# Moving the first weight split of a feed-forward layer from tile 1 of the pooling stage to tiles 5 to 7

## The chip, the cores and the metric

The kernel runs on all 8 cores of one Trainium2 chip. Each core computes its own share of the output and no core waits for another inside the kernel. The metric is the device time of one execution in microseconds, that of the slowest core. The kernel is written instruction by instruction for each engine, with semaphores; each engine works through its own queue in the order in which the program writes it.

## The reference

One inference step of a two-layer decoder trunk for a prompt (1024 tokens and 16 meta tokens) and for 8 samples of 8 new tokens each. Layer 0 mixes by pooling, layer 1 by latent attention; each is followed by a SwiGLU feed-forward part, and after each of the four parts comes a layer norm:

```python
for i in range(DEPTH):                      # DEPTH = 2
    if i == 0:
        mix = pool_mixer(h, ...)            # trailing means of 2, 4, 8, 16 rows, minus the row, times pool_w, pool_scale
    else:
        mix = mla_out(attention(mla_project(h, ...)), w_uv, w_o)
    h = layer_norm(ALPHA * h + mix, ln_g[i, 0], ln_b[i, 0])
    h = layer_norm(ALPHA * h + (silu(h @ w_gate) * (h @ w_up)) @ w_down, ln_g[i, 1], ln_b[i, 1])
```

D_MODEL is 1024, D_FF is 2816, all inputs are float32. Besides the outputs of the trunk the step returns the new pooling state and the new latent rows of the attention cache.

## The kernel before

Each core has the whole prompt as eight tiles of 128 rows (its own tile first) and a ninth, the tail, with its sample's 8 new rows and the 16 meta rows. XR holds the rows, 128 partitions x 9 tiles x 1024. Products of the first feed-forward part are made of fp32r numbers: each operand is split into a high part (rounded) and a low part (the difference), and `split_product` (lines 427 to 429) sums high x high, low x high and high x low.

The **pooling stage** goes over the tiles t = 0 to 8 in every engine's queue:
- TensorE: `pool_windows(t)` (line 477) makes the pooled columns by a banded matrix, `mix(t)` (line 492) multiplies them by pool_w, and `turn0(t - 3)` (line 434) transposes the finished tile t - 3.
- ScalarE: `normalise(t - 1)` (line 950), `std(t)` (line 944), `pool_copy(t + 2)` (line 931 with PLT), and from t = 3 `high0(t - 3)`, which rounds the transposed tile into XH.
- VectorE: adds the mix to ALPHA times XR (line 1266), takes mean and variance (lines 1215, 1217), adds the 16 carried rows in `pool_halo(t + 2)` (line 1249), takes XL = tile - XH in `low0(t - 3)` (line 1254), and makes the scales (lines 1221, 1227). The tail's gain and bias are VectorE's too (lines 1273 and 1285).
- GpSimd: `gain_bias(t)`, two operations on the normalised tile (lines 1613 and 1615); TensorE's `turn0(t)` waits for them.

The **first feed-forward part** has 22 chunks n of 128 hidden columns. For each, `gate_up(n, j)` runs over three thirds j of the tokens, first 24 matmuls of gate, then 24 of up. Its weights come into RAWG (two chunks, gate m = 0 and up m = 1) by DMA from SP's queue; ScalarE rounds them into WGH (`split_gate_up`, line 931), GpSimd takes WGL = RAWG - WGH (`gate_up_low`, line 1619). TensorE waits for the count gu_low at gate's first matmul and again at up's first. SP loads chunk n + 1 into RAWG once gu_low says that chunk n is split, and then, at n = 1, the weights w_dkv. In the first chunk, transposes of tiles 6, 7 and 8 stand between the matmuls, the first of them in the middle of the up half of j = 0.

In the kernel before, the split of chunk 0 stands at tile 1, in ScalarE's loop and in GpSimd's. Behind its loop GpSimd computes page indices (lines 1642 and 1644), which are used much later.

Of the kernel before, what the change touches and what calls it, by code (L numbers as in the profile page):

```python
# [77 lines left out]
def rows(t):  # L78
    return P if t < TAILSLOT else TAIL


def cols(t):
    return slice(t * P, t * P + rows(t))
# [7 lines left out]
def norms(q):  # L91

    return sum(1 for k in range(q + 1) if k not in VECTOR_NORMS)
# [7 lines left out]
def hybrid_trunk(nc, a):  # L101
    ctx = ExitStack()
    with ctx:
# [128 lines left out]
        def chunked(b, r):  # L232

            return ps[:, b:b + 2, :].rearrange("p a (c n) -> p (a c) n", n=P)[:, :, 0:r]
# [692 lines left out]
        def _(act):  # L927
            S = UNITS.index("S")

            def copy(out, in_, scale=1.0):  # L930
                return act.activation(out, in_, ACT.Copy, scale=scale)  # L931

            def pool_copy(t):

                r, b = rows(t), band_bank(t)
                act.wait_ge(pool_mm, t + 2 if t >= 1 else 1)
                if t >= 2:
                    act.wait_ge(mix_mm, t - 1)
                lo = CARRY if t < TAILSLOT else 0
                copy(PLT[:, t % 2, :, lo:r], chunked(b, P)[:, :, lo:r]).then_inc(pool_ev_act, 1)  # L940

            def std(q, r):
                act.wait_ge(mean_var, q + 1)
                act.activation(SD[0:r, q:q + 1], MV[0:r, q, 1:2], ACT.Sqrt, bias=EPS[0:r, :]).then_inc(deviation, 1)

            def normalise(q, t):

                r = rows(t)
                act.wait_ge(shift, norms(q))
                act.activation(XR[0:r, t, :], XR[0:r, t, :], ACT.Identity, bias=NM[0:r, q:q + 1], scale=RS[0:r, q:q + 1]  # L950
                               ).then_inc(normed, 1)

            def high0(t):
                act.wait_ge(turned, t + 1)
                copy(XH[:, :, cols(t)], chunked(6, rows(t))).then_inc(high_t, 1)

            def split_gate_up(n, m):

                act.wait_ge(gu_in[m], 16 * (n + 1))
                if n >= 1:  # L960
                    act.wait_ge((gate_mm, up_mm)[m], 3 * n)
                    act.wait_ge(gu_low, 2 * (n - 1) + m + 1)
                copy(WGH[:, m], RAWG[:, m]).then_inc(gu_high, 1)
# [25 lines left out]
            for t in range(NT + LAG0):  # L989
                if 1 <= t <= NT and t - 1 not in VECTOR_NORMS:  # L990
                    normalise(t - 1, t - 1)
                if t < NT:
                    std(t, rows(t))
                if t + 2 < NT:
                    pool_copy(t + 2)
                if t == 1:
                    split_gate_up(0, 0)
                    split_gate_up(0, 1)
                if LAG0 <= t < NT:
                    high0(t - LAG0)  # L1000

            for n in range(NF):
                for j in range(3):
# [180 lines left out]
            def column_norm(k):  # L1184
                _, _, bias, out = LN_PARTS[k]
                for half in (0, 1):
                    part = slice(4 * half, 4 * half + 4)
                    act.wait_ge(centred, 2 * k + half + 1)
                    act.activation(SQR[:, part], YT[:, part], ACT.Square).then_inc(squared, 1)
                act.wait_ge(ln_var, k + 1)  # L1190
                act.activation(RN[:], ps[:, LN_BANKS[k][1], 0:NQ], ACT.Sqrt, bias=EPS[:], scale=1.0 / D).then_inc(ln_sd, 1)
                for c in range(DC):
                    act.wait_ge(ln_scaled, DC * k + c + 1)
                    act.activation(out[:, c], YT[:, c], ACT.Identity, bias=bias[:, c:c + 1]).then_inc(ln_shifted, 1)  # L1194
# [10 lines left out]
        def _(dve):  # L1205
# [366 lines left out]
            def column_norm(k):  # L1572
                before, gain, _, _ = LN_PARTS[k]
                for g, (lo, n) in enumerate(GROUPS):
                    part = slice(lo, lo + n)
                    if k == 0:
                        dve.wait_ge(o_mm, g + 1)
                    else:
                        dve.wait_ge(down1, NF + g)
                    dve.scalar_tensor_tensor(YT[:, part], before[:, part], ALPHA, three(4 * k + g, n), ALU.mult, ALU.add  # L1580
                                             ).then_inc(residual, 1)
                dve.wait_ge(residual, 3 * k + 3)
                dve.wait_ge(ln_mean, k + 1)
                mean = ps[:, LN_BANKS[k][0], 0:NQ].unsqueeze(1).broadcast_to([P, 4, NQ])
                for half in (0, 1):
                    part = slice(4 * half, 4 * half + 4)
                    dve.scalar_tensor_tensor(YT[:, part], mean, -1.0 / D, YT[:, part], ALU.mult, ALU.add).then_inc(centred, 1)
                dve.wait_ge(ln_sd, k + 1)
                dve.reciprocal(RN[:], RN[:]).then_inc(ln_inv, 1)
                dve.wait_ge(ln_inv, k + 1)  # L1590
                dve.wait_ge(squared, 2 * k + 2)
                dve.wait_ge(centred, 2 * k + 2)
                for c in range(DC):
                    dve.scalar_tensor_tensor(YT[:, c], YT[:, c], gain[:, c:c + 1], RN[:], ALU.mult, ALU.mult
                                             ).then_inc(ln_scaled, 1)
# [12 lines left out]
        def _(pool):  # L1608
            def gain_bias(t, r, q, counts, before):

                row = XR[0:r, t, :]
                pool.wait_ge(normed, norms(q))
                pool.tensor_tensor(row, row, GB[0:r, 0, :], ALU.mult).then_inc(counts, 1)
                pool.wait_ge(counts, before + 1)
                pool.tensor_tensor(row, row, GB[0:r, 1, :], ALU.add).then_inc(counts, 1)

            def gate_up_low(n, m):
                pool.wait_ge(gu_high, 2 * n + m + 1)
                pool.tensor_tensor(WGL[:, m], RAWG[:, m], WGH[:, m].bitcast(F32), ALU.subtract).then_inc(gu_low, 1)  # L1619
# [14 lines left out]
            for t in range(NT):  # L1634
                if t not in VECTOR_NORMS:
                    gain_bias(t, rows(t), t, gained, 2 * norms(t) - 2)
                if t == 1:
                    gate_up_low(0, 0)
                    gate_up_low(0, 1)

            pool.wait_ge(page_at, 32)
            pool.tensor_scalar(IDX[:], PTB[:], PAGE, None, ALU.mult).then_inc(page_at, 1)
# [29 lines left out]
            for i in range(NT):  # L1672
                t = LN1_ORDER[i]
# [152 lines left out]
```

## Time and profile before

| | us |
|---|---|
| median of 3 runs | 1187.25 (1186.0, 1187.25, 1199.98) |
| profiled execution | 1184.61 |
| its span, slowest core (core 2) | 1182.8 |
| spans of the cores | 1180.0 to 1182.8 |
| TensorE busy in core 2 | 1153.7 |
| VectorE, GpSimd, ScalarE busy | 468.6, 287.2, 229.1 |

A span goes from a core's first instruction to its last; the profiled execution's own time is 1.8 us more. The granted clock of TensorE was 0.995 to 0.997 of full speed (2.4 GHz) in the mean. Times in the rows are microseconds from the core's start unless marked ns. An idle time in brackets is that of the engine before the instruction, and the arrow names what ended it.

### The profile page before, as it was taken

To read this page: it belongs to the slowest core of one execution; us is meant where nothing else is said; L and a number is where in the kernel's file an instruction comes from. 1 tells how busy PE (TensorE), PEld (TensorE's weight loads), DVE (VectorE), ACT (ScalarE), POOL (GpSimd) and SP (SyncE) were. 2 spreads that over 40 slices of the span, in tenths; PEclk is the share of its full clock that TensorE was granted. 3 is DMA by queue.
4 is the path that set the end of the run, shared out by engine and by line. 5 is a ranking of instruction groups with operands and counts; after the bars stand their busy time and mean duration, and the time that the engine had idled before them with its cause. 6 is when DMAs were issued, how large, how long until landed. Compare 5 with 4: busy or idle time off the path is not lost.

```text
span 1182.8 us, 17046 instructions; the slowest of 8 cores (1180.0 to 1182.8 us)
## 1 busy us (share of the span) xinstructions
PE 1153.7 (98%) x7203; PEld 1059.5 (90%) x7203; DVE 468.6 (40%) x854; ACT 229.1 (19%) x386; POOL 287.2 (24%) x213
## 2 busy tenths in 40 slices
PE   8999999999999999999999999999999899989997
PEld 7889999999999999999999999999699778989996
DVE  3561455523744422444432344442865422220002
ACT  2541111121111101111101111111264432120002
POOL 1773333123333213332312333222523000000000
PEclk9999999999999999999999999999999999999999
DMA  8410111100111110111110011111700500399810
GB/s 260 137 45 1 54 54 54 54 22 33 55 54 54 54 54 2 54 54 54 54 54 21 34 54 54 54 54 44 232 8 10 178 1 1 112 331 346 315 73 19
DMA packets 21232, 94.54 MB, mean 80 GB/s; under 512 B 3996, under 2 KB 5188, under 8 KB 17572
## 3 DMA queue, kind: packets, MB, share of 16 engines
q1 hardware_dynamic: 20772, 92.14, 23.3%
q8 instruction: 57, 0.93, 0.3%
q0 software_dynamic: 384, 1.31, 0.3%
q14 instruction: 19, 0.16, 0.0%
HBM read 92.69 MB, written 0.87 MB: 79 GB/s over the span
## 4 chain that ended last, share of the span: by engine, by line
PE 92%; DVE 2%; SPq 2%; DMA 1%; ACT 1%; issue 1%; POOL 0%; ACTq 0%; DVEq 0%
PE ps L427 24%; PE ps L429 23%; PE ps L428 23%; PE ps L902 7%; PE ps L912 3%; SPq L314 2%; DMA RAWG<-w_gate_up 1%; PE ps L492 1%; PE ps L844 1%; PE ps L554 1%; PE ps L434 1%; PE ps L783 1%; PE ps L672 1%; PE ps L619 1%; DVE XR L1327 0%
## 5 line engine op out<-in xcount | busy, mean ns | idle before, releaser
L427 PE MATMUL ps<-XH,WGH 128*128 128x350 f32 (+1 forms) x1056 | 341.2, 323 | 0.3 <-POOL WGL L1619 0.3
L429 PE MATMUL ps<-XH,WGL 128*128 128x350 f32 (+1 forms) x1056 | 340.2, 322 | 0.0
L428 PE MATMUL ps<-XL,WGH 128*128 128x350 f32 (+1 forms) x1056 | 340.0, 322 | 0.0
L1327 DVE SCALAR_TENSOR_TENSOR XR<-XR,ps 128x512 f32<-128x512 f32 x352 | 241.0, 687 | 6.9 <-PE ps L429 1.4
L1301 DVE TENSOR_TENSOR HF<-SG,ps 128x350 f32<-128x350 f32 (+1 forms) x66 | 34.3, 519 | 424.2 <-PE ps L429 413.1
L427 PEld LDWEIGHTS ps<-XH,WGH 128*128 128x128 f32 x1056 | 198.4, 188 | 1.8 <-issue 0.5
L429 PEld LDWEIGHTS ps<-XH,WGL 128*128 128x128 f32 x1056 | 199.2, 189 | 0.0
L428 PEld LDWEIGHTS ps<-XL,WGH 128*128 128x128 f32 x1056 | 198.4, 188 | 0.8
L1619 POOL TENSOR_TENSOR WGL<-RAWG,WGH 128x1024 fp32r<-128x1024 f32 x44 | 106.2, 2415 | 268.9 <-ACT WGH L931 268.9
L427 PE MATMUL ps<-WDH,HH 128*128 128x512 f32 x336 | 134.6, 401 | 0.0
L429 PE MATMUL ps<-WDH,HL 128*128 128x512 f32 x336 | 133.1, 396 | 0.0
L428 PE MATMUL ps<-WDL,HH 128*128 128x512 f32 x336 | 132.4, 394 | 0.0
L1629 POOL TENSOR_TENSOR HL<-HF,HH 128x350 fp32r<-128x350 f32 (+1 forms) x66 | 57.7, 874 | 265.0 <-DVE HH L1305 265.0
L980 ACT ACTIVATE SG<-ps 128x350 f32<-128x350 f32 (+1 forms) x66 | 30.5, 462 | 363.9 <-PE ps L429 363.9
L902 PE MATMUL ps<-XQ,RING 128*128 128x136 f32 x704 | 86.7, 282 | 2.4 <-ACT XQ L1194 2.4
L902 PEld LDWEIGHTS ps<-XQ,RING 128*128 128x128 f32 x704 | 84.8, 193 | 2.6 <-issue 2.6
L931 ACT ACTIVATE WGH<-RAWG 128x1024 fp32r<-128x1024 f32 x44 | 46.7, 1061 | 207.9 <-DMA RAWG<-w_gate_up 205.1
L427 PEld LDWEIGHTS ps<-WDH,HH 128*128 128x128 f32 x336 | 63.2, 188 | 22.4 <-issue 8.6
L429 PEld LDWEIGHTS ps<-WDH,HL 128*128 128x128 f32 x336 | 63.1, 188 | 14.9
L428 PEld LDWEIGHTS ps<-WDL,HH 128*128 128x128 f32 x336 | 63.1, 188 | 14.5
L1623 POOL TENSOR_TENSOR WDL<-RAWD,WDH 128x1024 fp32r<-128x1024 f32 x21 | 51.2, 2437 | 1.3 <-ACT WDH L931 0.8
L1603 DVE TENSOR_TENSOR H<-SGL,ps 128x136 f32<-128x136 f32 x22 | 6.5, 297 | 113.1 <-PE ps L902 113.1
(229 smaller groups left out, 1203.4 us busy)
## 6 DMA issues: line engine op xcount, KB each, us to landing
RING<-w_ffn SPq DMA_DIRECT2D x22, 1536.0 KB, 13.3
RAWG<-w_gate_up SPq DMA_DIRECT2D x44, 512.0 KB, 5.7
RAWD<-w_down SPq DMA_DIRECT2D x22, 512.0 KB, 4.0
XR<-x_tiles SPq DMA_DIRECT2D x8, 512.0 KB, 15.5
WO<-w_o SPq DMA_DIRECT2D x8, 512.0 KB, 11.8
WDQ<-w_dq SPq DMA_DIRECT2D x1, 2048.0 KB, 11.6
WUQN<-w_uq_nope SPq DMA_DIRECT2D x1, 2048.0 KB
WKRAW<-w_dkv SPq DMA_DIRECT2D x1, 1280.0 KB, 5.4
```

The costliest lines, as they stand in the source:

```text
L427: pe.matmul(out, w[0], x[0], start=start, stop=False)
L428: pe.matmul(out, w[0], x[1], start=False, stop=False)
L429: return pe.matmul(out, w[1], x[0], start=False, stop=stop)
L902: ins = pe.matmul(ps[:, 2 * m + n % 2, 0:NQ], w[:, DC * m + c, :], XQ2[:, c, :], start=(c == 0), stop=(c == DC - 1))
L912: ins = pe.matmul(ps[:, 4 + b, at:at + NQ], w[:, 2 * DC + o, :], H1[:, n % 2, :], start=(n == 0 and at == 0), stop=(n == NF - 1 and (at == ...
L931: return act.activation(out, in_, ACT.Copy, scale=scale)
L980: act.activation(SG[:, i % 2, 0:w], ps[:, i % 2, 0:w], ACT.Silu).then_inc(silu_done, 1)
L1301: dve.tensor_tensor(HF[:, q, 0:w], SG[:, q, 0:w], ps[:, 2 + q, 0:w], ALU.mult).then_inc(hid, 1)
L1327: dve.scalar_tensor_tensor(XR[:, t, ds], XR[:, t, ds], ALPHA if n == 0 else 1.0, ps[:, b + half, :], ALU.mult, ALU.add).then_inc(added, 1)
L1619: pool.tensor_tensor(WGL[:, m], RAWG[:, m], WGH[:, m].bitcast(F32), ALU.subtract).then_inc(gu_low, 1)
L1623: pool.tensor_tensor(DOWN_LOW[n], RAWD[:], DOWN_HIGH[n].bitcast(F32), ALU.subtract).then_inc(dn_low, 1)
L1629: pool.tensor_tensor(HL[:, n % 2, lo:hi], HF[:, i % 2, 0:hi - lo], HH[:, n % 2, lo:hi].bitcast(F32), ALU.subtract).then_inc(hid_low, 1)
```

## The change

The first split of the weights moves. ScalarE rounds the gate chunk at the end of tile 5 and the up chunk at the end of tile 6, each behind `high0`; GpSimd takes the gate chunk's low part after tile 6's gain and bias, and the up chunk's after tile 7's. No instruction is added or removed, and the DMA of the weights is issued where it was.

```diff
@@ ScalarE, pooling stage
                 if t + 2 < NT:
                     pool_copy(t + 2)
-                if t == 1:
-                    split_gate_up(0, 0)
-                    split_gate_up(0, 1)
                 if LAG0 <= t < NT:
                     high0(t - LAG0)
+                if t in (5, 6):
+                    split_gate_up(0, t - 5)
@@ GpSimd, pooling stage
             for t in range(NT):
                 if t not in VECTOR_NORMS:
                     gain_bias(t, rows(t), t, gained, 2 * norms(t) - 2)
-                if t == 1:
-                    gate_up_low(0, 0)
-                    gate_up_low(0, 1)
+                if t in (6, 7):
+                    gate_up_low(0, t - 6)
```

## Rows read from the trace of the kernel before

**Rows 1.** The page: busy time by engine, and the chain that ended last.

```profile
PE 1153.7 (98%) x7203; PEld 1059.5 (90%) x7203; DVE 468.6 (40%) x854; ACT 229.1 (19%) x386; POOL 287.2 (24%) x213
...
PE 92%; DVE 2%; SPq 2%; DMA 1%; ACT 1%; issue 1%; POOL 0%; ACTq 0%; DVEq 0%
```

**Rows 2.** The list of cores: span and mean granted clock.

```profile
core 1: 1182.0 us, clock 0.997
core 2: 1182.8 us, clock 0.996
```

**Rows 3.** Timeline, TensorE, core 2: start, duration, engine, line, what, idle before.

```profile
38.82 1.04 PE L434 MATMUL ps<-IDF,XR 128*128 128x128 f32 x8
41.92 5.38 PE L492 MATMUL ps<-PW,PLT 128*128 128x256 f32 x16 [2.07 <-DVE XR L1266]
```

**Rows 4.** Windows, TensorE, core 2: stretch, length, busy (count), granted clock, DMA.

```profile
42.90:45.90 3.00, 3.00 (x8) 0.50 0.35 134
```

**Rows 5.** Timeline, ScalarE, core 1.

```profile
33.30 1.06 ACT L931 ACTIVATE WGH<-RAWG 128x1024 fp32r<-128x1024 f32 x1 [3.37 <-DMA RAWG<-w_gate_up]
...
35.55 1.23 ACT L950 ACTIVATE XR<-XR,NM,RS 128x1024 f32<-128x1024 f32 x1
...
57.38 1.24 ACT L950 ACTIVATE XR<-XR,NM,RS 128x1024 f32<-128x1024 f32 x1 [1.61 <-DVE NM L1227]
...
63.11 1.24 ACT L950 ACTIVATE XR<-XR,NM,RS 128x1024 f32<-128x1024 f32 x1 [1.61 <-DVE NM L1227]
...
95.15 1.06 ACT L931 ACTIVATE WGH<-RAWG 128x1024 fp32r<-128x1024 f32 x1 [2.45 <-issue]
```

**Rows 6.** Timeline, VectorE, core 1.

```profile
37.80 0.29 DVE L1249 TENSOR_TENSOR PLT<-ps,HC 128x128 f32<-128x128 f32 x1 [3.77 <-ACT PLT L931]
...
38.32 1.21 DVE L1266 SCALAR_TENSOR_TENSOR XR<-XR,ps 128x1024 f32<-128x1024 f32 x1
...
57.27 1.21 DVE L1266 SCALAR_TENSOR_TENSOR XR<-XR,ps 128x1024 f32<-128x1024 f32 x1
...
71.27 2.26 DVE L1273 SCALAR_TENSOR_TENSOR XR<-XR,MV,GB 24x1024 f32<-24x1024 f32 x1
...
74.77 2.09 DVE L1285 SCALAR_TENSOR_TENSOR XR<-XR,RS,GB 24x1024 f32<-24x1024 f32 x1
```

**Rows 7.** Timeline, TensorE, core 1.

```profile
32.83 3.62 PE L492 MATMUL ps<-PW,PLT 128*128 128x256 f32 x16
...
39.68 3.69 PE L492 MATMUL ps<-PW,PLT 128*128 128x256 f32 x16 [0.57 <-DVE XR L1266]
...
69.23 0.41 PE L427 MATMUL ps<-XH,WGH 128*128 128x350 f32 x1
...
73.16 0.32 PE L427 MATMUL ps<-XH,WGH 128*128 128x350 f32 x1
```

**Rows 8.** Timeline, GpSimd, core 1.

```profile
36.86 2.37 POOL L1613 TENSOR_TENSOR XR<-XR,GB 128x1024 f32<-128x1024 f32 x1 [6.52 <-ACT XR L950]
...
41.61 4.70 POOL L1619 TENSOR_TENSOR WGL<-RAWG,WGH 128x1024 fp32r<-128x1024 f32 x2
46.26 2.36 POOL L1613 TENSOR_TENSOR XR<-XR,GB 128x1024 f32<-128x1024 f32 x1
...
51.02 2.37 POOL L1613 TENSOR_TENSOR XR<-XR,GB 128x1024 f32<-128x1024 f32 x1
...
72.53 3.25 POOL L1615 TENSOR_TENSOR XR<-XR,GB 128x1024 f32<-128x1024 f32 x1
75.76 1.21 POOL L1642 TENSOR_SCALAR IDX<-PTB 128x8 int32<-128x8 int32 x1
77.05 0.20 POOL L1644 TENSOR_TENSOR IDX<-IDX,IOT 128x8 int32<-128x8 int32 x1
```

**Rows 9.** The page, DMA issues: count, size of one, median us to landing.

```profile
RAWG<-w_gate_up SPq DMA_DIRECT2D x44, 512.0 KB, 5.7
```

**Rows 10.** Windows, TensorE, core 1, in the feed-forward part.

```profile
100.00:200.00 100.00, 99.75 (x571) 1.00 0.16 48
```

## Prediction

> **What bounds the kernel now.** I read the page first: busy time by engine and the chain that ended last. TensorE is busy 98% of the span and holds 92% of the chain [rows 1]. So the time is the sum of TensorE's work and of the stretches in which it waits, and the change matters only by what it does to those waits. Then the list of cores, since a program on eight cores lasts as long as its slowest: core 2 is the slowest with 1182.8 us, core 1 follows with 1182.0 [rows 2]. The two have to be looked at apart, because the stage that changes does not cost them the same.
>
> Next the timeline of TensorE in core 2. After the transposes of tile 0 it waits 2.07 us for VectorE before the channel mix of tile 4, and that mix takes 5.38 us where one takes 3.62 us elsewhere [rows 3, 7]. The windows say why: in the 3 us from 42.9 the granted clock is 0.50, that is 1.2 GHz instead of 2.4 [rows 4]. Core 2 thus loses 2.07 us of waiting and 1.76 us of clock. In core 1 the same wait is 0.57 us, and its mix takes 3.69 us: no clock lost [rows 7].
>
> Last the chain behind this wait, in core 1. ScalarE sits 3.37 us at the DMA of the gate weights (it stands in its queue at tile 1), rounds both chunks, and only at 35.55 gets to normalise tile 1 [rows 5]. VectorE meanwhile sits 3.77 us at the copy of the pooled tile 4 that ScalarE owes it; so it adds tile 3's mix into XR only at 38.32 [rows 6], though that mix began at 32.83 and needs 3.62 us [rows 7]. That wait is what the change removes.
>
> **The removed wait, in core 1.** With nothing at tile 1, ScalarE goes on with tile 2 when its data come, VectorE has tile 4's columns in time, and line 1266 for tile 3 starts as soon as the mix ends, at 32.83 + 3.62 = 36.5 instead of 38.32: 1.8 us earlier. From there to tile 6 VectorE runs without slack: 57.27 - 38.32 = 18.95 us for three tiles [rows 6], so I let the whole stage move by 1.8 us: tile 6's addition goes to 55.4, and TensorE is ready for the first feed-forward matmul at 69.23 - 1.8 = 67.4 [rows 7]. Core 2 gets 2.07 + 1.76 = 3.8 us back, its wait and its clock loss [rows 3].
>
> **ScalarE's copies at their new places.** Two roundings of 1.06 us [rows 5]. Before normalising tile 5 ScalarE idles 1.61 us for VectorE [rows 5], and as long before tile 6. The copies stand right there, behind `high0`, so they cost nothing: 1.61 us covers 1.06. Without that cover they would cost at most 1.06 us each. The weights had landed when ScalarE left them at 35.55, some 20 us ahead of tile 5, so no DMA is waited for.
>
> **GpSimd's low parts at their new places.** GpSimd takes 4.76 us for a tile's gain and bias (46.26 to 51.02), and 2.35 us for one low part (4.70 for two) [rows 8]. Before, both low parts were made at 41.6 to 46.3, long ahead of their reader. Now I follow GpSimd in core 1:
> - ScalarE normalises tile 6 at 63.11 - 1.8 = 61.3 [rows 5]; GpSimd starts 1.31 us after ScalarE does, as at tile 1 (35.55 to 36.86) [rows 5, 8], so at 62.6. Tile 5 was done by then, since VectorE's period of 6.3 us is longer than the 4.76 us of a tile.
> - Tile 6's gain and bias end at 62.6 + 4.76 = 67.4. The low part of the gate chunk ends at 67.4 + 2.35 = 69.7.
> - Tile 7's gain and bias: 69.7 + 4.76 = 74.5. The low part of the up chunk: 74.5 + 2.35 = 76.8.
> - VectorE's two operations on the tail (lines 1273 and 1285, both with two SBUF inputs) fall into this stretch. Before, GpSimd's line 1615 beside them took 3.25 us instead of 2.36, and line 1642, which handles 128x8 elements, took 1.21 us where its neighbour of the same size took 0.20 [rows 8]. That is 0.9 + 1.0 = 1.9 us. They delayed an index computation that nobody waited for; now what stands behind them is the up chunk. It ends at 76.8 + 1.9 = 78.7. The bounds are 0 and 1.9 us; I take 1.9, as the two operations still come in the same order and while GpSimd is busy.
>
> Line 1273 took 2.26 us and line 1285 2.09 us, against 1.21 us for line 1266 on as many columns [rows 6]: VectorE pays as well. The Trainium skill ("SBUF — State Buffer", Who interferes with whom) calls the port pair that both engines share an exclusive lock, held for a whole instruction. The longer rows of both engines agree with that. By the rule each of the two delays is one full VectorE operation, about 1.1 us by half of the 2.26 and 2.09, and the sum below would be 0.3 us higher than with my 1.9.
>
> **What TensorE then does.** `gate_up(0, 0)` waits for the gate chunk at its first matmul and for the up chunk at its 25th. First stall: ready at 67.4, weights at 69.7, so 2.3 us. Gate half: 73.16 - 69.23 = 3.93 us [rows 7], to 73.7. Second stall: until 78.7, so 5.0 us. The up half began at 73.16 before; now it begins at 78.7 or a little later: +5.6 us for core 1. Seen from the moment at which TensorE is ready, every core has the same 2.3 + 5.0 us of new stall; what differs is the old wait that it gets back, 1.8 us in core 1 and 3.8 in core 2. So core 2 comes to +3.5 us, and core 1 ends last.
>
> **The clock.** A stall of 2.07 us was followed by 3.4 us or so at 1.2 GHz and cost 1.76 us of work [rows 3, 4]; one of 0.57 us cost nothing [rows 7]. Now there are stalls of 2.3 and 5.0 us. A fall after the first hides in the second, as the gate half has 5 us to spare. One after the second costs between 0 (if it lies in the stall) and 1.76 us, and two in a row 3.5 us. I take 1.5 us.
>
> **What is queued behind.** SP reloads the chunks of n = 1 only when the low parts are made, so now at 69.7 and 78.7, with 5.7 us to landing [rows 9]: 84.4. ScalarE rounds the second of them at 95.15 [rows 5], and now later still: over 10 us of slack. The transfer of `w_dkv` queued behind them starts after 79 us and is read at n = 3. The transposes of tiles 6 to 8 stand inside `gate_up`, behind tile gains that end by 76.4: nobody waits. Later nothing gives time back: from 100 to 200 us core 1's TensorE is busy 99.75 of 100 us [rows 10].
>
> **Sum.** Core 1: 1182.0 + 5.6 + 1.5 = 1189.1 us of span, against 1182.8 of the slowest before: +6.3 us. The profiled execution took 1184.61 us: 1190.9. The median of the runs shown, 1187.25, lies 2.6 us above it (one of three runs at 1199.98 is far off): by it 1193.6. I take 1192.0, about between.
>
> **Rivals.**
> - *Faster*: GpSimd has the up chunk's low part in time, and the removed wait is all that counts. For that it must be written by 67.4 + 3.9 = 71.3 us, 7.4 us before my 78.7; past 73.2 core 1 is slower than before. For it speaks that both old stalls are real and that ScalarE's place is free. Against it, tile 7's gain and bias alone take 4.76 us and stand ahead in GpSimd's queue. Price: core 1 at 1182.0 - 1.8 = 1180.2, so -2.6 us: 1182.0 against the profiled run, 1184.6 against the median. Chance 0.06.
> - *No difference*: the stall comes but is repaid later, in waits of TensorE that the weights or the attention part end. Against it speak the 99.75 us in 100. Price 0: 1184.6 to 1187.3. Chance 0.08.
> - *Much slower*: as forecast, and the clock falls more than twice, or ScalarE's copies push the chain of tiles 6 to 8 (2 x 1.06 us), or the late reloads catch n = 1. With one more clock loss of 1.8 us, 2.1 us of copies and 4 us of weights: 6.3 + 7.9 = 14 us, 1199 to 1201. Chance 0.10.
> - The forecast, stalls at both halves: 0.76.
>
> **Range.** The forecast's own bounds: +5.6 - 1.9 = 3.7 for core 1 without lock and clock, less the 0.8 by which core 2 leads, so +2.9 on 1184.61: 1187.5. Above: 5.6 + 3.5 - 0.8 = +8.3, and 1 us for cores that lose more than core 1, on 1187.25: 1196.5. It leaves out faster and much slower, 0.16. A kernel time here is told apart from no change at about 2%, 24 us; all cases lie inside: faster by more 0.01, within 0.98, slower by more 0.01.
>
> **What would show it.** Right: TensorE waits for WGL of line 1619 ahead of line 427, about 2 and then 5 us, between 67 and 79 us; no wait of ScalarE for RAWG at tile 1; line 1266 of tile 3 at 36.5 in core 1; a low part of GpSimd ending near 69.7, the other near 78.7; a granted clock of 0.50 somewhere from 68 to 83 us; the rest of the span unmoved against the up half. Wrong: a WGL wait under 2 us in all, tile 6's gain ending before 65 us, or TensorE idle after 100 us changed by more than 2 us.

## The result, and the profile after

| | before | changed |
|---|---|---|
| median of 42 runs, us | 1186.31 | 1190.86 |
| ratio of the undisturbed runs | | 1.0042 (95%: 1.0030 to 1.0054) |
| profiled execution, us | 1184.61 | 1193.54 |
| spans of its cores, us | 1180.0 to 1182.8 | 1186.0 to 1191.7 |

The change costs 4.6 us by the medians. By the 2% that was set it is no difference; by its interval it is slower. The forecast of 1192.0 is 1.1 us above the median. The same instruction has a lower line number in the changed kernel: one lower from line 1000 on (its line 1265 is line 1266 before; 1612, 1614 and 1618 are 1613, 1615 and 1619), two lower behind GpSimd's loop (1640 is 1642). GpSimd's low part, line 1618, is line 1621 in `warm` and 1619 in `act1` below.

The page of the changed kernel (core 3, its slowest), busy time by engine and two of the costliest groups, answers to [rows 1]:

```profile
PE 1157.9 (97%) x7203; PEld 1063.4 (89%) x7203; DVE 468.0 (39%) x854; ACT 229.2 (19%) x386; POOL 287.1 (24%) x213
...
PE 93%; DVE 3%; POOL 2%; ACT 1%; issue 1%; another core or an unknown queue 0%; ACTq 0%; DVEq 0%
...
L427 PE MATMUL ps<-XH,WGH 128*128 128x350 f32 (+1 forms) x1056 | 342.5, 324 | 5.8 <-POOL WGL L1618 5.7
...
L1618 POOL TENSOR_TENSOR WGL<-RAWG,WGH 128x1024 fp32r<-128x1024 f32 x44 | 106.0, 2410 | 272.2 <-ACT WGH L931 272.2
```

GpSimd now has 2% of the chain and had none. TensorE waits 5.7 us ahead of line 427 for WGL, where it waited 0.3, as the same group of the page before shows:

```profile
L427 PE MATMUL ps<-XH,WGH 128*128 128x350 f32 (+1 forms) x1056 | 341.2, 323 | 0.3 <-POOL WGL L1619 0.3
```

The rest is read in core 1, as ahead of the prediction. First its ScalarE timeline, against [rows 5]:

```profile
29.74 1.24 ACT L950 ACTIVATE XR<-XR,NM,RS 128x1024 f32<-128x1024 f32 x1 [0.68 <-DVE NM L1226]
...
52.97 1.06 ACT L931 ACTIVATE WGH<-RAWG 128x1024 fp32r<-128x1024 f32 x1
54.69 1.24 ACT L950 ACTIVATE XR<-XR,NM,RS 128x1024 f32<-128x1024 f32 x1 [0.67 <-DVE NM L1226]
...
58.70 1.06 ACT L931 ACTIVATE WGH<-RAWG 128x1024 fp32r<-128x1024 f32 x1
60.42 1.24 ACT L950 ACTIVATE XR<-XR,NM,RS 128x1024 f32<-128x1024 f32 x1 [0.67 <-DVE NM L1226]
```

Tile 1 is normalised at 29.74 instead of 35.55, with no wait for a DMA. The two roundings stand where ScalarE idled 1.61 us, and 0.67 us of idleness is left behind each: they cost nothing.

VectorE and TensorE, timelines of core 1, against [rows 6, 7]:

```profile
35.62 1.22 DVE L1265 SCALAR_TENSOR_TENSOR XR<-XR,ps 128x1024 f32<-128x1024 f32 x1 [0.68 <-PE ps L492]
...
68.62 1.29 DVE L1272 SCALAR_TENSOR_TENSOR XR<-XR,MV,GB 24x1024 f32<-24x1024 f32 x1
...
71.18 2.08 DVE L1284 SCALAR_TENSOR_TENSOR XR<-XR,RS,GB 24x1024 f32<-24x1024 f32 x1
```

```profile
31.96 3.62 PE L492 MATMUL ps<-PW,PLT 128*128 128x256 f32 x16
...
38.08 3.62 PE L492 MATMUL ps<-PW,PLT 128*128 128x256 f32 x16
...
65.76 1.06 PE L434 MATMUL ps<-IDF,XR 128*128 128x128 f32 x8 [0.45 <-DVE XL L1253]
68.98 0.40 PE L427 MATMUL ps<-XH,WGH 128*128 128x350 f32 x1 [2.15 <-POOL WGL L1618]
...
77.81 0.43 PE L427 MATMUL ps<-XH,WGH 128*128 128x350 f32 x1 [4.75 <-POOL WGL L1618]
...
82.19 0.41 PE L427 MATMUL ps<-XH,WGH 128*128 128x350 f32 x1
```

VectorE adds tile 3 as soon as the mix is there, 3.66 us after the mix starts; before it was 5.49 us. The mix of tile 4 starts without a wait at 38.08. Both stalls are there, 2.15 and 4.75 us. In this execution core 1's mix of tile 3 starts 0.87 us earlier than in the one before. So the measure for the stage is the time from the start of that mix, which the change doesn't touch, to the start of the up half. It is 73.16 - 32.83 = 40.33 us before and 77.81 - 31.96 = 45.85 us now: +5.52 us. The last line, the first matmul behind the transposes of tile 6, is used for the clock below.

GpSimd, timeline of core 1, against [rows 8]:

```profile
61.74 2.35 POOL L1612 TENSOR_TENSOR XR<-XR,GB 128x1024 f32<-128x1024 f32 x1 [0.92 <-ACT XR L950]
64.17 2.36 POOL L1614 TENSOR_TENSOR XR<-XR,GB 128x1024 f32<-128x1024 f32 x1
66.49 2.34 POOL L1618 TENSOR_TENSOR WGL<-RAWG,WGH 128x1024 fp32r<-128x1024 f32 x1
68.80 3.37 POOL L1612 TENSOR_TENSOR XR<-XR,GB 128x1024 f32<-128x1024 f32 x1
72.25 3.21 POOL L1614 TENSOR_TENSOR XR<-XR,GB 128x1024 f32<-128x1024 f32 x1
75.42 2.33 POOL L1618 TENSOR_TENSOR WGL<-RAWG,WGH 128x1024 fp32r<-128x1024 f32 x1
77.73 0.23 POOL L1640 TENSOR_SCALAR IDX<-PTB 128x8 int32<-128x8 int32 x1
```

This is the cause in seven lines. Tile 6 starts when ScalarE lets it, at 61.74. Then GpSimd works without a gap to 77.7, and TensorE's two waits end with its two low parts. Beside VectorE's two operations the gain and the bias of tile 7 take 3.37 and 3.21 us instead of 2.36. The index computation took 1.21 us before, when line 1285 ran beside it; now it stands behind the low part and takes 0.23.

The granted clock, in the windows of TensorE in core 1 and then core 2:

```profile
69.00:72.90 3.90, 3.90 (x24) 1.00 0.42 134
72.90:77.80 4.90, 0.16 (x2) 1.00 0.00 0
77.80:81.20 3.40, 3.39 (x13) 0.57 0.74 190
```

```profile
69.00:73.00 4.00, 3.58 (x14) 0.58 0.56 110
78.00:82.00 4.00, 3.73 (x16) 0.65 0.61 114
```

Core 1 runs the gate half at full clock, stalls for 4.75 us and falls to 1.2 GHz just behind the stall, where it has to pay. Core 2 falls behind both stalls. What the fall costs is read from the start of the up half to the first matmul behind the transposes of tile 6, in core 1 at 75.88 before:

```profile
75.88 0.40 PE L427 MATMUL ps<-XH,WGH 128*128 128x350 f32 x1
```

That is 75.88 - 73.16 = 2.72 us before and 82.19 - 77.81 = 4.38 us now, 1.66 us more; the mean of the eight cores is 4.10 us, against 2.71. In the whole profile six of the eight cores fell in or ahead of the gate half, where the second stall hides it, and seven fell in the up half.

The two slowest cores of this one execution, core 3 with 1191.7 us and core 2 with 1191.5, have one more loss: near 850 us, in the last sums of the feed-forward part, VectorE waits 3.6 and 2.8 us for something that the profile calls remote, and TensorE behind it 3.9 and 2.5 us. The clock falls after that wait too; in core 3:

```profile
853.30:857.00 3.70, 3.63 (x16) 0.66 0.01 4
```

The median of the 42 runs is 2.7 us below this execution, so I give it no part in the explanation; what VectorE waited for stays open.

One thing is needed to read what follows: in the chip time of the experiments most cores ran one or two stretches of some 180 us at a mean granted clock of 0.81, whatever the kernel, some with the pooling stage in them and some only behind 920 us, which makes most executions 15 to 35 us longer, so single cores whose mean clock was 0.99 or more are compared below and called undisturbed.

### The profile page after: what moved, and what is told of

Its sections match the earlier page's. It is cut to its first block, busy times and chain, and to the rows that moved or that the text cites. A ratio compares the mean times of both kernels' runs of the same rounds, so it can differ in the third digit from the quotient of the medians.

```text
span 1191.7 us, 17046 instructions; the slowest of 8 cores (1186.0 to 1191.7 us)
## 1 busy us (share of the span) xinstructions
PE 1157.9 (97%) x7203; PEld 1063.4 (89%) x7203; DVE 468.0 (39%) x854; ACT 229.2 (19%) x386; POOL 287.1 (24%) x213
## 4 chain that ended last, share of the span: by engine, by line
PE 93%; DVE 3%; POOL 2%; ACT 1%; issue 1%; another core or an unknown queue 0%; ACTq 0%; DVEq 0%
PE ps L427 24%; PE ps L429 23%; PE ps L428 23%; PE ps L902 7%; PE ps L912 3%; PE ps L844 1%; PE ps L492 1%; PE ps L554 1%; PE ps L783 1%; PE ps L477 1%; PE ps L434 1%; PE ps L672 1%; PE ps L619 1%; POOL WGL L1618 1%; DVE BNS L1214 1%
```

## The experiments

Each kernel is the changed one with the edit shown. Ratios of executions are given but tell little here. The table takes the undisturbed cores of all executions of a kernel together, whichever chip they ran on. When whole executions are redrawn at random, its differences move by about 1 us either way.

| kernel | median span of undisturbed cores, us (cores) | against the changed kernel |
|---|---|---|
| before | 1182.2 (120) | -5.1 |
| changed | 1187.3 (329) | 0 |
| `again` | 1188.0 (6) | +0.7 |
| `lock` | 1185.1 (40) | -2.2 |
| `warm` | 1186.3 (46) | -1.0 |
| `act1` | 1190.7 (26) | +3.4 |
| `both6` | 1182.1 (34) | -5.2 |
| `early` | 1180.0 (36) | -7.3 |

Theory: GpSimd's queue sets the start of the up half. Rivals: ScalarE's displaced roundings are the loss; the low clock is the main loss; nothing gained in this stage is kept.

**The mark.** No edit.

> The changed kernel once more, as the mark for the runs beside it. 1190.9 us, 4.6 above before. In the trace TensorE waits about 2.2 us for the gate chunk's low part and 4.7 us for the up chunk's (less where the gate half ran at the low clock).

Ratio against before 1.0114 (1.0015 to 1.0212); the six undisturbed cores had 1188.0. Core 6 was one of them, and waited 2.15 and 3.37 us. With so few cores it only says that the level is the same. It also says that the loss is not a matter of the chip: 38 undisturbed cores of before on this same chip had 1182.8, 5.2 us less.

**VectorE's two operations on the tail, cut to 32 columns.** The gain and bias of the tail are left out for the other 992 columns.

```diff
-    dve.scalar_tensor_tensor(XR[0:r, t, :], XR[0:r, t, :], MV[0:r, t, 0:1], GB[0:r, 0, :], ...
+    dve.scalar_tensor_tensor(XR[0:r, t, 0:32], XR[0:r, t, 0:32], MV[0:r, t, 0:1], GB[0:r, 0, 0:32], ...
...
-    dve.scalar_tensor_tensor(XR[0:r, t, :], XR[0:r, t, :], RS[0:r, t:t + 1], GB[0:r, 1, :], ...
+    dve.scalar_tensor_tensor(XR[0:r, t, 0:32], XR[0:r, t, 0:32], RS[0:r, t:t + 1], GB[0:r, 1, 0:32], ...
```

> The changed kernel with VectorE's two operations on the tail (lines 1273 and 1285) cut to 32 of 1024 columns, so the tail's gain and bias are left out for the other 992. Theory (GpSimd's queue sets the start of the up half, and each of the two operations holds GpSimd up by about 1 us): the up chunk's low part comes 2.0 us earlier, the second wait falls from 4.75 to about 2.7 us, and the time from 1190.9 to about 1188.9. Rival (those operations cost GpSimd nothing that the end sees; the loss is ScalarE's displaced copies or the clock): the waits and the time stay, 1190.9.

> The kernel of `lock` again (the tail's gain and bias on 32 of 1024 columns; undisturbed cores before: median 1184.9 us against 1187.3). Theory: 2.0 to 2.4 us less than the changed kernel, 1188.5 to 1188.9, and the second wait for WGL 2.0 us shorter. Rival: 1190.9.

Ratio 1.0049 (1.0011 to 1.0086) in the first measurement, with 1.0114 for the changed kernel beside it; undisturbed cores 2.2 us below the changed kernel. GpSimd's timeline of an undisturbed core (`lock_b`, core 3), and its TensorE's wait:

```profile
67.65 2.35 POOL L1618 TENSOR_TENSOR WGL<-RAWG,WGH 128x1024 fp32r<-128x1024 f32 x1
69.96 2.36 POOL L1612 TENSOR_TENSOR XR<-XR,GB 128x1024 f32<-128x1024 f32 x1
72.40 2.42 POOL L1614 TENSOR_TENSOR XR<-XR,GB 128x1024 f32<-128x1024 f32 x1
74.78 2.35 POOL L1618 TENSOR_TENSOR WGL<-RAWG,WGH 128x1024 fp32r<-128x1024 f32 x1
```

```profile
77.19 0.43 PE L427 MATMUL ps<-XH,WGH 128*128 128x350 f32 x1 [1.42 <-POOL WGL L1618]
```

3.37 became 2.36 and 3.21 became 2.42: 1.8 us less, where 1.9 us was the term. The up half starts 44.07 us after the mix of tile 3 instead of 45.85. In this profile all eight cores fell in the gate half, waited only 0.2 to 1.6 us a second time and ran the up half at full clock. The stretch of the up half that was 4.10 us in the mean of the changed kernel is 2.82 here, so the stage as a whole is 1.8 + 1.3 = 3.1 us shorter, of which the spans show 2.2; where the other 0.9 us went stays open. The one undisturbed execution took 1189.27 us, a little above the 1188.5 to 1188.9 that were expected. The rival that these operations cost nothing is out.

**Matmuls in the stalls.** Eight matmuls of ones ahead of the first wait and 19 ahead of the second, into a bank whose content is overwritten before it is read.

```diff
                     if j == 0:
+                        if n == 0:
+                            for _ in range((8, 19)[m]):
+                                pe.matmul(ps[:, 3, 0:P], ONES[:], ONES[:], start=True, stop=True)
                         pe.wait_ge(gu_low, 2 * n + m + 1)
```

> The changed kernel with 8 matmuls of ones (128x128, result never read) ahead of TensorE's wait for the gate chunk and 19 ahead of its wait for the up chunk, sized to fill most of both stalls. Theory (the stalls themselves cost 3.5 to 4, the low clock that follows them 1 to 1.7 us more in the cores that end last): no granted clock of 0.5 between 60 and 90 us, and 1189.2 to 1189.9 instead of 1190.9. Rival 1 (the low clock is hidden in the second stall): 1190.9. Rival 2 (the clock is the main part of the loss and not the waiting): 1187.5 or less.

> The kernel of `warm` again (undisturbed cores before: median 1186.4 us, all within 1185.9 to 1187.6). Theory: 1.5 to 2.3 us less than the changed kernel's 1190.9 for the slowest core, as every core now ends where the ones without a clock loss did. Rival (clock hidden): 1190.9.

Ratio 1.0031 (0.9984 to 1.0079) in the first measurement. In the profile of `warm_b` all cores were undisturbed, spans 1185.2 to 1186.5 us. TensorE in its core 1, timeline and windows (the trace has two records for each of the added matmuls):

```profile
66.98 1.95 PE L530 MATMUL ps<-ONES 128*128 128x128 f32 x16
69.23 0.43 PE L427 MATMUL ps<-XH,WGH 128*128 128x350 f32 x1 [0.29 <-POOL WGL L1621]
...
73.19 4.40 PE L530 MATMUL ps<-ONES 128*128 128x128 f32 x38
78.17 0.43 PE L427 MATMUL ps<-XH,WGH 128*128 128x350 f32 x1 [0.58 <-POOL WGL L1621]
```

```profile
72.90:77.80 4.90, 4.70 (x41) 1.00 0.00 0
77.80:81.20 3.40, 3.03 (x21) 1.00 0.60 159
```

The granted clock stays at 1.00 in this stage in all eight cores, and the weights are as late as in the changed kernel: the up half starts 45.9 us after the mix of tile 3. The first matmul behind the transposes of tile 6 comes 2.83 us after that, against 4.10 in the mean of the changed kernel, 1.3 us less, and a core gains 1.0 us in the median. So the low clock costs 1.0 us of the 5.1, and the waiting is the rest. Rival 1 and rival 2 are both out for the single core. For the slowest core the gain is open: two undisturbed executions took 1188.3 and 1191.37 us against a median of 1190.86.

**ScalarE's roundings back at tile 1**, GpSimd's low parts late.

```diff
+                if t == 1:
+                    split_gate_up(0, 0)
+                    split_gate_up(0, 1)
                 if LAG0 <= t < NT:
                     high0(t - LAG0)
-                if t in (5, 6):
-                    split_gate_up(0, t - 5)
```

> The changed kernel with ScalarE's two roundings put back to tile 1; GpSimd's low parts stay after tiles 6 and 7. Theory (ScalarE's half of the change is the gain, GpSimd's half the loss): the old wait at tile 1 returns and is paid on top of both stalls, 1.8 us in a core like core 1 and 3.8 in one like core 2, so 1192.5 to 1195. Rival (ScalarE's copies at tiles 5 and 6 push the chain of VectorE and are the loss): not above 1190.9, rather 1187 to 1189.

> The kernel of `act1` again, for a trace of cores at full clock (20 such cores gave a median span of 1191.2 us against 1187.3 for the changed kernel). Theory: ScalarE's wait at tile 1 is back, line 1266 of tile 3 is as late as before, and the first feed-forward matmul of a core starts 2.2 us later than before; the up half another 5 us. 1193 to 1195. Rival (the copies at tiles 5 and 6 were the loss): 1187 to 1189.

Ratios 1.0016 (0.9973 to 1.0059) and 1.0127 (1.002 to 1.0233): taken by themselves they settle nothing. Undisturbed cores are 3.4 us above the changed kernel and 8.5 above before. Core 3 of `act1_b` had a full clock; its ScalarE, and its TensorE:

```profile
32.41 1.06 ACT L931 ACTIVATE WGH<-RAWG 128x1024 fp32r<-128x1024 f32 x1 [2.55 <-DMA RAWG<-w_gate_up]
...
34.70 1.23 ACT L950 ACTIVATE XR<-XR,NM,RS 128x1024 f32<-128x1024 f32 x1
```

```profile
70.83 0.40 PE L427 MATMUL ps<-XH,WGH 128*128 128x350 f32 x1 [2.19 <-POOL WGL L1619]
...
79.67 0.45 PE L427 MATMUL ps<-XH,WGH 128*128 128x350 f32 x1 [4.76 <-POOL WGL L1619]
```

The old wait is back, and both stalls follow at their full size. Its up half starts 46.9 us after the mix of tile 3, in the other three undisturbed cores 48.0 to 49.6. ScalarE's half of the change is the gain; that its roundings at tiles 5 and 6 were the loss is out.

**Both low parts between tile 6 and tile 7.**

```diff
-                if t in (6, 7):
-                    gate_up_low(0, t - 6)
+                if t == 6:
+                    gate_up_low(0, 0)
+                    gate_up_low(0, 1)
```

> The changed kernel with both low parts after tile 6's gain and bias, tile 7's behind them; one change of place for one operation of 2.35 us. Theory (the second stall is tile 7's 4.8 us plus VectorE's 2 us): the gate wait stays at 2.2 us, the up wait is gone or under 0.5 us, and the time is 1185.5 to 1187, about as before. Rival (GpSimd is too late for the up half in any order, since tile 7 is then needed): 1189 to 1191.

> The kernel of `both6` again, for the same reason (four undisturbed cores, median 1181.2 us). Theory: the up half starts at most 0.5 us after its weights are wanted, 1185 to 1186.3. Rival: 1189 or more.

Ratio 1.0003 (0.9992 to 1.0014) in the first measurement and 1.0150 (1.0098 to 1.0202) in the second, where no execution of `both6` was undisturbed in all cores and five of before were. Undisturbed cores: 1182.1 us, as before. In core 3 of `both6_b` (undisturbed) GpSimd and TensorE:

```profile
67.27 5.67 POOL L1618 TENSOR_TENSOR WGL<-RAWG,WGH 128x1024 fp32r<-128x1024 f32 x2
72.90 3.37 POOL L1612 TENSOR_TENSOR XR<-XR,GB 128x1024 f32<-128x1024 f32 x1
```

```profile
69.70:75.20 5.50, 5.44 (x24) 0.69 0.35 102
```

No core waits for the up chunk any more, and moving one operation of 2.3 us ahead of tile 7 gives the 5.2 us back. What is left of the loss is the first stall of 2.15 us, and the old wait that is gone makes up for it: the gate half starts 37.0 us after the mix of tile 3, against 37.3 in the mean before. In this core a fall of the clock behind it now is paid, as no second stall hides it: its up half starts at 42.5 us after the mix, in two undisturbed cores without the fall at 41.0.

**The same four instructions earlier:** ScalarE at tiles 3 and 4, GpSimd behind tiles 4 and 5.

```diff
-                if t in (5, 6):
-                    split_gate_up(0, t - 5)
+                if t in (3, 4):
+                    split_gate_up(0, t - 3)
...
-                if t in (6, 7):
-                    gate_up_low(0, t - 6)
+                if t in (4, 5):
+                    gate_up_low(0, t - 4)
```

> The changed kernel with the same four instructions three and two tiles earlier: ScalarE rounds at tiles 3 and 4, GpSimd takes the low parts after tiles 4 and 5, where it idles 1.5 us before the next tile. Theory (the removed wait is worth 1.8 to 3.8 us, and only the place in GpSimd's queue loses it): no wait of TensorE for WGL in chunk 0, first feed-forward matmul at the time the changed kernel is ready for it (66.8 us in its core 1), and 1183 to 1184.5 us against 1186.3 before. Rival (a gain in the pooling stage is not kept, whatever the place): 1186.3.

> The kernel of `early` again: in its first measurement the whole chip ran most cores at a lower granted clock through the pooling stage, and only single cores show the effect (median 1180.0 us of span against 1182.5 before and 1187.3 changed). Theory: 2.5 us below before where the clock is full, 1183.8. Rival (no gain): as before, 1186.3.

> The kernel of `early` a third time, for a ratio against before with an interval; two undisturbed executions gave 1183.2 and 1184.2 us against 1184.5 to 1186.8 before. Theory (2 to 2.5 us of the removed wait kept): ratio 0.998. Rival (nothing kept): 1.000.

Undisturbed cores: 1180.0 us, 7.3 below the changed kernel and 2.2 below before. Two undisturbed executions of `early_b` took 1183.21 and 1184.22 us, those of before beside them 1184.46 to 1186.81 (five). The measured ratios are 0.9944 (0.9827 to 1.0061) for `early` and 1.0088 (1.0035 to 1.0141) for `early_c`, none of `early_b`. The last speaks against a gain; of its 104 cores only four were undisturbed, with 1179.2 to 1182.7 us. In its profile, though, the up half starts 38.5 to 38.6 us after the mix of tile 3 in all eight cores, whatever their mean clock, so this stage was as early there as in `early_b`. A gain is measured for cores at full clock, 2.2 us in the medians (redrawn: 0.8 to 2.8), and for whole executions it isn't settled. GpSimd and TensorE in core 1 of `early_b`:

```profile
54.54 2.37 POOL L1618 TENSOR_TENSOR WGL<-RAWG,WGH 128x1024 fp32r<-128x1024 f32 x1
...
61.62 2.36 POOL L1618 TENSOR_TENSOR WGL<-RAWG,WGH 128x1024 fp32r<-128x1024 f32 x1
```

```profile
65.87 1.06 PE L434 MATMUL ps<-IDF,XR 128*128 128x128 f32 x8 [0.45 <-DVE XL L1253]
66.69 0.41 PE L427 MATMUL ps<-XH,WGH 128*128 128x350 f32 x1
...
73.48 1.06 PE L434 MATMUL ps<-IDF,XR 128*128 128x128 f32 x8 [0.75 <-DVE XL L1253]
```

The last low part is made by 64.0, and TensorE goes from the transposes to the feed-forward part without a wait. The up half starts 38.6 us after the mix of tile 3 in every core, against 39.5 to 43.1 before. Not all of that lead is kept. The last line is a new wait, in the middle of the up half, for VectorE. GpSimd's tile 7 now comes at the same moment as VectorE's first operation on the tail, and this time it is VectorE that waits:

```profile
68.73 3.46 DVE L1272 SCALAR_TENSOR_TENSOR XR<-XR,MV,GB 24x1024 f32<-24x1024 f32 x1
```

Line 1272 takes 3.46 us instead of 1.29, and XL behind it is late. From the start of the up half to the first matmul behind the transposes of tile 6 it is 3.7 us instead of 2.7, so 1.0 us of the lead of 2.6 us (38.6 against a mean of 41.2) is lost again.

## Why the prediction came out as it did

Point by point, by its own steps; numbers from the mix of tile 3 on are core 1's.

- **The removed wait.** 1.8 us in core 1: line 1266 of tile 3 comes 3.66 us after the mix starts, before 5.49. Right to 0.1 us.
- **ScalarE's copies cost nothing.** Right: 0.67 us of idleness behind each, and `act1`, which takes them away, is slower.
- **GpSimd's queue.** Forecast: 2.3 and 5.0 us of stall; measured 2.15 and 4.75 us. The up half was forecast 5.6 us later and is 5.5 us later, measured from the mix of tile 3.
- **VectorE's operations on the tail, 1.9 us.** `lock` took them away: 1.8 us.
- **What is queued behind.** ScalarE rounds n = 1 later by as much as TensorE is; nothing new waits there.
- **The clock, 1.5 us.** For core 1 in the profile the size is right: 1.66 us. Over the eight cores it is 1.4 us, and `warm` gives 1.0 us in the median of cores, so for the kernel as a whole the term was up to 0.5 us too high. The prediction had the place right, a fall behind the first stall hidden in the second. Seven of eight cores paid in the profile, but not all do in every run.
- **The sum for the slowest core, 6.3 us.** This step was too high: 4.6 us by the medians, 5.0 by the ratio. It took core 1, the core with the small old wait, for the one that keeps a small wait. But which core has it is drawn anew in each execution: the start of the up half after the mix was 39.5 to 43.1 us before, where the end of ScalarE's wait depended on a DMA [rows 5], and is 45.85 us in every core now. So the mean core loses 45.85 - 41.2 = 4.7 us (41.2 is the mean of the eight cores before), plus the clock. With the 1.0 us of `warm` that makes 5.7 us, where the undisturbed cores lost 5.1; the other 0.6 us stays open. The slowest core before was slow partly by the old wait itself, and the change makes the stage the same for all.
- **Core 1 ends last.** It doesn't: its span was forecast as 1189.1 us and is 1186.9, the third shortest of eight. The stage came as forecast, 5.5 us of waiting and 1.7 us of clock; but its mix of tile 3 started 0.87 us earlier, and behind the stage it took 1.4 us less than before. Neither is an effect that the prediction named. The slowest cores were 2 and 3, by the loss at 850 us.

The forecast of 1192.0 came nearer than its sum, as it was taken between two bases, 1184.61 and 1187.25, and the median of before over 42 runs is 1186.31: 1186.31 + 6.3 would be 1192.6. That it is only 1.1 us off is in part luck, since the choice between the two bases has no ground in the mechanism and a sum for one core stood for the slowest of eight. Of the rivals, *faster* has its mechanism in the kernel, as the old wait is gone, but only `early` keeps a gain, 2.2 us in cores at full clock. *No difference* is out, as the half that starts late ends late. *Much slower* didn't come.

## What to carry to other kernels

An operation that is moved out of a wait has to be placed by its reader's need on every engine that it passes: find the idle time between two tiles on each (here 1.6 us on ScalarE, 1.5 us on GpSimd up to tile 5) and count what stands between the new place and the reader in that engine's queue. An idle time that is too short for the operation (2.35 us into 1.5 us in `early`) pushes what follows, and that can meet another engine's work where it didn't before. Work at the end of a queue collects the delays of everything ahead of it, here VectorE's two operations, which had cost nothing as long as only an index computation stood behind them. And where cores take turns at being slow, compare a stage by an anchor inside the core, not by the core that happened to end last.

## What the runs showed of the hardware

- An operation of GpSimd beside VectorE's operations with two SBUF inputs takes 1.0 and 0.8 us longer, nearly a whole operation of VectorE: 3.37 and 3.21 us instead of 2.36 and 2.42 with those cut to 32 columns. Whichever came second waited: line 1272 took 1.29 us in the changed kernel, where it was first, and 3.46 us in `early`, where GpSimd was; line 1284 took 2.08 us. That is the exclusive lock of the Trainium skill ("SBUF — State Buffer", Who interferes with whom), and this case's trace agrees.
- In the profile of the changed kernel a wait of 2.15 us was followed by a fall to 1.2 GHz in six of eight cores, and a second one of 2.0 to 4.75 us in seven of eight; matmuls without a use in the stalls kept 1.00 in all eight (`warm_b`).
